# Sample attention with rows by sample in four column groups of the array, and loads, norm blocks and results in another order

## The diff under test

It has these parts.

1. **Sample attention by sample.** Rows are ordered 32 * bl + 16 * bh + head, for sample b = bl + 4 * bh. `Qm` has 32 columns for each sample (16 of them zeros), and four samples' matmuls go to four groups of 32 columns of the array and to four groups of 32 rows of the bank. Values the same, with `pTm` of 32 columns. `ksT` has four buffers instead of two, their halves copied by ACT and by DVE. The adds of the prompt's compressed outputs stand between the steps of the samples' softmax on DVE.
2. **Loads.** Page and compression loads follow all kv weight loads. Pages have eight buffers, and the second half of them and all of the values' pages stand ahead of or right behind the modulation weights.
3. **Compression.** Pair 16/17 has its products ahead of the compressed keys' second layer and its turns behind; pair 18/19 stands in the middle of `hidden(1)`.
4. **Norm blocks.** `mod_boundary` has another order, the 28 bias products all stand ahead of kv, the sample columns of `modulate` go behind tile 1, both `mods` of the gate go behind the reciprocal in `mean`, ACT's `rows` behind its `root`, and a Sqrt of one column (`warm`) stands ahead of each output projection.
5. **Output projection of attention.** ACT makes both first high halves of its weights ahead of the output copy.
6. **Results.** x is turned, copied and sent by halves of its columns.

```diff
@@ smask and tabr: rows by sample @@
-            if b != r % 8:
+            if b != r // 32 + 4 * (r // 16 % 2):
@@ SP: pages @@
             def cached_part(c, i):
-                for s in range(4):
-                    n = 8 * c + 4 * i + s
-                    if n >= 4:
-                        hold(sp, S["page_tr"], n - 3)
+                for s in range(4 * i, 4 * i + 4):
+                    if c == 1:
+                        sp.wait_ge(S["page_tr"], s + 1)
...
             for c, slot in enumerate(KV_SLOTS):
-                if c == 3:
-                    sp.wait_ge(S["hlo_ready"], 27)
-                    cached_part(0, 0)
-                    sp.wait_ge(S["w1_zero"], 1)
-                    cmp_weights(0)
-                    sp.dma_start(wg_raw[:, :, :], w_qg[:, :, 1024:1072]).then_inc(S["gate_w_in"], 16)
...
+            sp.wait_ge(S["hlo_ready"], 27)
+            cached_part(0, 0)
+            sp.wait_ge(S["w1_zero"], 1)
+            cmp_weights(0)
+            sp.dma_start(wg_raw[:, :, :], w_qg[:, :, 1024:1072]).then_inc(S["gate_w_in"], 16)
             sp.wait_ge(S["unit_done"], UBASE["q"])
+            cached_part(0, 1)
             mod_weights(16)
             mod_weights(17)
-            cached_part(0, 1)
             cached_part(1, 0)
+            cached_part(1, 1)
             sp.wait_ge(S["hid_done"], 1)
-            sp.wait_ge(S["cmp_done"], 1)
+            sp.wait_ge(S["pe_tr"], 1)
             cmp_weights(1)
-            cached_part(1, 1)
@@ PE: norm blocks @@
-                mod_product(q)
+                mod_product(q, range(4))
                 norm_sum(m)
+                mod_product(q, range(4, KT))
                 mod_product(q + 1)
                 mod_transpose(q)
-                mod_product(q + 2)
                 mod_transpose(q + 1)
+                mod_pair(q + 2)
                 if extra is not None:
                     extra()
-                mod_product(q + 3)
-                mod_transpose(q + 2)
-                norm_tiles(m + 1, range(4))
-                mod_transpose(q + 3)
-                norm_tiles(m + 1, range(4, KT))
+                norm_tiles(m + 1, range(KT))
...
-            block_bias(0, 12)
-            phase("kv", h_hi, h_lo, waits=[("hlo_ready", 9 * 2 + 2)],
-                  between=lambda k: block_bias(12 + 2 * k, 14 + 2 * k))
+            block_bias(0, 28)
+            phase("kv", h_hi, h_lo, waits=[("hlo_ready", 9 * 2 + 2)])
@@ PE: compression @@
+                    if c == 1 and r == 16:
+                        mod_pair(18)
                     last = mm(pn[:, 0:162], w1b[:, r, :], RT[:, :, r:2592:32], start=(r == 0), stop=(r == 31))
...
+            mod_product(16)
+            mod_product(17)
             pe.wait_ge(S["hid_act"], 1)
             mm(pnb[1][:, 0:160], w2b[:, 0, :], hx[:, :, :], start=True, stop=True).then_inc(S["cmp_done"], 1)
-            mod_pair(16)
+            mod_transpose(16)
+            mod_transpose(17)
@@ PE: keys of the samples @@
-            for b in range(NS + 1):
-                if b < NS:
-                    key_transposes(b)
-                if b >= 1:
...
-                    for gp in range(2):
-                        last = mm(s_old, Qm[:, gp, 128 * (b - 1):128 * b], ksT[(b - 1) % 2][:, gp, :],
-                                  start=(b == 1 and gp == 0), stop=(b == NS and gp == 1))
-                    last.then_inc(S["s_sc"], 1)
+            for bh in range(2):
+                for bl in range(4):
+                    key_transposes(4 * bh + bl)
+                pe.wait_ge(S["q_set"], 1)
+                for k, name in enumerate(("sk_sb_a", "sk_sb_v")):
+                    pe.wait_ge(S[name], 4 * bh + 4)
+                    for bl in range(4):
+                        b = 4 * bh + bl
+                        last = mm(s_old[32 * bl:32 * bl + 32, :], Qm[:, k, 32 * b:32 * b + 32], ksT[bl][:, k, :],
+                                  start=(b < 4 and k == 0), stop=(b >= 4 and k == 1))
+                last.then_inc(S["s_sc"], 1)
@@ PE: values of the samples, results @@
-                for j in range(4):
-                    last = mm(o_all, pTm[:, j, 128 * b:128 * b + 128], vld[b % 4][:, j, :], start=(b == 0 and j == 0), stop=False)
+                for j in range(4):
+                    for bl in range(4):
+                        last = mm(o_all[32 * bl:32 * bl + 32, :], pTm[:, j, 4 * bh + bl, :], vld[bl][:, j, :],
+                                  start=(bh == 0 and j == 0), stop=False)
...
-            pe.wait_ge(S["x_updated"], 9 * 4)
             for n in range(10):
+                kk, i = divmod(n, 5)
...
+                    pe.wait_ge(S["x_updated"], 9 * 3 + 4 * kk + k + 2)
@@ ACT @@
             def out_phase(name, m, second=False):
-                if name == "attn_out":
-                    split_hi(name, 0, 0)
-                    split_hi(name, 0, 1)
+                if m is not None:
+                    fn(warm[:, :], epst[:, :], ACT.Sqrt)
...
+                rows(16 + 2 * c, 18 + 2 * c)
                 act.wait_ge(S["hid_lin"], c + 1)
                 fn(hz[:, :, :], hy[:, :, :], ACT.Tanh, scale=math.sqrt(2.0 / math.pi)).then_inc(S["hid_tanh"], 1)
...
+            split_hi("attn_out", 0, 0)
+            split_hi("attn_out", 0, 1)
             act.wait_ge(S["sv_done"], NS + 1)
             fn(oR[:, :], pnb[0][:, 0:256], ACT.Copy).then_inc(S["oR_kept"], 1)
@@ DVE @@
             def mean(m, during=None):
-                if during is not None:
-                    mods(during, during + 1)
                 dve.wait_ge(S["rms_ready"], m + 1)
                 v.reciprocal(rstd[:, :], rstd[:, :]).then_inc(S["rs_ready"], 1)
+                if during is not None:
+                    mods(during, during + 2)
...
+            for b in range(NS):
+                dve.wait_ge(S["sk_tr"], b + 1)
+                if b >= 4:
+                    dve.wait_ge(S["s_sc"], 1)
+                v.tensor_copy(ksT[b % 4][:, 1, :], (pm[1], pu[0][:, 512:1024])[b % 2]).then_inc(S["sk_sb_v"], 1)
...
             v.tensor_scalar(smx[:, 0:3], smx[:, 0:3], -1.0, None, ALU.mult).then_inc(S["sS_bias"], 1)
+            add_compressed(range(3))
             dve.wait_ge(S["s_exp"], 1)
...
             last.then_inc(S["s_p"], 1)
+            add_compressed(range(3, 8))
@@ SP: results @@
+            for kk in range(2):
+                for i in range(4):
+                    sp.wait_ge(S["y_kept"], 5 * kk + i + 1)
+                    sp.dma_start(O["y_prompt"][0, 128 * i:128 * i + 128, 512 * kk:512 * kk + 512],
+                                 yt[:, i, 512 * kk:512 * kk + 512]).then_inc(S[f"y_out{kk}"], 16)
```

193 lines of the change are left out of this document (92 added, 101 removed).

## The computation

```python
def modulated_norm(x, c, w_mod, b_mod, g):
    shift, scale, gate = jnp.split(c @ w_mod + b_mod, 3, axis=-1)
    h = rmsnorm(x, g) * (1 + scale[:, None, :]) + shift[:, None, :]
    return h, gate[:, None, :]
# each of the four sub-layers:  x <- x + gate * rmsnorm(sublayer(h))

def shared_kv(x, c, past_kv, past_win, page_table, kv_mod_w, kv_mod_b, kv_norm_g, w_kv, cmp_pe, cmp_w1, cmp_w2):
    shift, scale = jnp.split(c @ kv_mod_w + kv_mod_b, 2, axis=-1)
    hk = rmsnorm(x, kv_norm_g) * (1 + scale[:, None, :]) + shift[:, None, :]
    kv = (hk @ w_kv).reshape(Bn, S, 6, N_KV, HEAD_DIM)   # k,v compressed, selected, window
    ...
def compress_blocks(rows, pe, w1, w2):                   # 32 rows to one, new and cached
    flat = ...                                           # 32 rows x 64 side by side, + pe
    return jax.nn.gelu(flat @ w1) @ w2
# attention, for each query row, head and branch:
    p = masked_softmax(q @ k.T + rel_bias[bucket(distance)], mask)
    o = gate_c * (p_c @ v_c) + gate_s * (p_s @ v_s) + gate_w * (p_w @ v_w)
```

## Baseline

| | |
|---|---|
| median of 3 runs | 1740.72 us (1730.84 to 1743.94) |
| the profiled execution | 1735.77 us |
| its span in the trace | 1734.0 us |
| mean granted TensorE clock | 0.954 |
| PE busy | 1580.2 us, 91% of the span |
| PEld / DVE / ACT / POOL busy | 82% / 45% / 36% / 12% |
| chain that ended last | PE 80%, DVE 6%, ACT 5%, DMA 3%, issue 3%, SPq 3% |
| of it line L773 (projections) | 62% |
| HBM traffic | 186.80 MB read, 10.45 MB written |

### Profiler output for the unedited kernel

How to read it: one execution, slowest core, us unless ns; L and a number is a source line. 1 busy time by engine, 2 the same in 40 slices (tenths; PEclk the granted TensorE clock), 3 DMA queues, 4 the chain that set the end, 5 groups by cost and what they waited for, 6 DMA issues and landing times.

```text
span 1734.0 us, 32662 instructions
## 1 busy us (share of the span) xinstructions
PE 1580.2 (91%) x12345; PEld 1418.6 (82%) x12345; DVE 778.9 (45%) x1381; ACT 617.0 (36%) x1085; POOL 200.7 (12%) x209
## 2 busy tenths in 40 slices
PE   5789998999999999899778999988898999999995
PEld 3689994999999999699557755554776999999994
DVE  2534425666236652612003266663036664266633
ACT  3423233433223332422114266652234433233322
POOL 0001121011001122000002200000220111011120
PEclk8899998999999999789889999998999999999997
DMA  8453356223323335343544011413382323233321
GB/s 298 150 167 92 91 183 229 61 87 104 101 73 91 91 113 173 111 112 110 175 131 100 13 26 26 159 32 94 114 310 72 96 86 113 71 91 89 112 71 55
DMA packets 269903, 193.81 MB, mean 112 GB/s; under 512 B 32714, under 2 KB 236794, under 8 KB 269676
## 3 DMA queue, kind: packets, MB, share of 16 engines
q1 hardware_dynamic: 267185, 184.38, 34.9%
q10 hardware_dynamic: 2634, 8.33, 1.4%
HBM read 186.80 MB, written 10.45 MB: 114 GB/s over the span
## 4 chain that ended last, share of the span: by engine, by line
PE 80%; DVE 6%; ACT 5%; DMA 3%; issue 3%; SPq 3%; ACTq 0%; POOL 0%; DVEq 0%
PE pu L773 62%; PE pm L967 2%; PE pn L891 2%; ACT Pb L1443 2%; PE pu L711 2%; PE pu L980 2%; PE pn L695 2%; DVE rstd L1620 1%; PE pu L957 1%; DMA w_raw<-in_a_w_in 1%; PE pu L991 1%; PE pu L723 1%; PE pu L1040 1%; DMA mw_z<-in_mod_w 1%; PE pn L957 1%
## 5 line engine op out<-in xcount | busy, mean ns | idle before, releaser
L773 PE MATMUL pu<-h_hi,w_hi 128*128 128x260 f32 x2240 | 460.6, 287 | 32.7 <-DVE h_lo L1640 16.8
L773 PE MATMUL pu<-h_hi,w_lo 128*128 128x260 f32 x2240 | 455.6, 285 | 0.0
L773 PE MATMUL pu<-h_lo,w_hi 128*128 128x260 f32 x2240 | 455.4, 285 | 0.0
L773 PEld LDWEIGHTS pu<-h_hi,w_hi 128*128 128x128 f32 x2240 | 349.5, 191 | 39.7 <-issue 14.5
L773 PEld LDWEIGHTS pu<-h_hi,w_lo 128*128 128x128 f32 x2240 | 350.0, 191 | 0.0
L773 PEld LDWEIGHTS pu<-h_lo,w_hi 128*128 128x128 f32 x2240 | 349.4, 191 | 0.0
L1666 DVE TENSOR_TENSOR w_lo<-w_raw,w_hi 128x1024 fp32r<-128x1024 f32 (+1 forms) x164 | 215.5, 1315 | 277.9 <-ACT w_hi L1129 229.8
L1129 ACT ACTIVATE w_hi<-w_raw 128x1024 fp32r<-128x1024 f32 (+1 forms) x158 | 175.9, 1117 | 71.2 <-PE pu L773 65.4
L773 PE MATMUL pu<-act_hi,w_hi 128*128 128x260 f32 x832 | 167.8, 283 | 0.1
L773 PE MATMUL pu<-act_hi,w_lo 128*128 128x260 f32 x832 | 167.7, 283 | 0.0
L773 PE MATMUL pu<-act_lo,w_hi 128*128 128x260 f32 x832 | 167.6, 283 | 0.0
(11 more groups left out here) (309 smaller groups left out, 1644.3 us busy)
## 6 DMA issues: line engine op xcount, KB each, us to landing
w_raw<-in_ffn_w_up SPq DMA_DIRECT2D x88, 512.0 KB, 3.8
mw_z<-in_mod_w SPq DMA_DIRECT2D x14, 2048.0 KB, 13.1
w_raw<-in_ffn_w_down SPq DMA_DIRECT2D x32, 704.0 KB, 4.6
w_raw<-in_a_w_in SPq DMA_DIRECT2D x24, 512.0 KB, 3.8
mw_w<-in_mod_w SPq DMA_DIRECT2D x6, 2048.0 KB, 11.5
mw_h<-in_mod_w SPq DMA_DIRECT2D x4, 2048.0 KB, 11.0
w_raw<-in_w_kv SPq DMA_DIRECT2D x12, 512.0 KB, 4.1
w_raw<-in_a_w_out SPq DMA_DIRECT2D x8, 512.0 KB, 3.7
```

The costliest lines, as they stand in the source:

```text
L773: last = mm(pu[slot][:, PSO + HALF * c:PSO + HALF * (c + 1)], w[:, k, :], h[:, k, HALF * c:HALF * (c + 1)], start=(k == 0 and w is w_hi[s] ...
```

## Expected

TensorE is busy in the projection loops, so the change touches the seams: 2.0 - 0 + 10.6 + 14.0 + 7.5 + 4.3 = 38.4 us, giving 1697.4 from the profiled execution or 1702.3 from the median; predicted 1699, range 1684 to 1714.

## Measured

Run time went down by 2.9%.

The changed kernel takes 1688.48 us in the median of three runs (1686.86 to 1690.52), against 1740.72 (1730.84 to 1743.94) before: a ratio of 0.9713, 95% interval 0.965 to 0.9777, **faster**. Its profiled execution has a span of 1686.7 us at a mean granted clock of 0.962, before 1734.0 at 0.954. The forecast was 1699 with a range of 1684 to 1714. The sum gave 38.4 us from one execution to the other; the two traces differ by 47.3.

The account below looks back on a forecast made before the run.

Parts of the forecast that it names:

- 15.5 us to the hidden products: Compression: hidden(0) starts 15.5 us after kv's end instead of 22, a gain of 6.5.
- 10.0 between the halves: Compression: second pages start 10.0 us behind the end of hidden(0) instead of 11.9, a gain of 2.0.
- 14.0 in all: Pages and compression: gains of 6.5, 2.0, 6.6 and -1.1 us, together 14.0.
- 10.6 forecast: Ahead of kv: the 28 bias products in one block, 10 at 0.2 and 18 at 0.48, take 10.6 us.
- No gain: Norm blocks without extra work: the same TensorE work stands behind the last landing, so the new order gives 0.
- 2.7 us loss ahead of kv: Norm block ahead of kv: `kept_rows` goes behind the landing, turns at half clock; it ends 2.7 us later.
- Modulate: Sample part of modulate moves between tiles 1 and 2: 0.5 us gained at each place, 2.0 in all.
- Keys: Sample attention: narrow key matmuls save array time, but loads bind; compressed rows' turns start 1.3 us earlier.
- the softmax: Sample attention: adds interleaved with softmax take 13.6 us instead of 18.8 to the first value product, a gain of 5.2.
- The first rival: Sample attention: loads don't bind, another 10 us for keys and 6 for values go: 1683 us; chance 0.07.
- groups apart: Sample attention: the column groups don't overlap, about 13 us less gain: 1712 us; chance 0.05.
- cold-seams rival: First kv unit at 1.2 GHz, longer norm block and cold sample stage take 12 us: 1711 us; chance 0.12.

Follow-up runs that it names:

- The two undoing experiments: Changed kernel with 16 of 28 bias products back between kv's k steps: 1703.41 us; with first-half page and compression loads back among kv weight loads: 1699.33 us.
- the control: The changed kernel itself, unaltered, run and profiled a second time beside the follow-up runs: 1692.05 us, ratio 0.9739.
- the last kernel: Changed kernel plus separate key and value buffers, two tile sums ahead of the fourth product, seven tiles updated before the third modulation row: 1662.44 us.

## Review

### Why the prediction was right, and where it was off

- **Compression, the mechanism right, the tenth luck.** 15.5 us to the hidden products were forecast, 15.2 came; 10.0 between the halves, 10.7 came; 14.0 in all, 14.0 came, with the gates' modulate, for which another 0.5 was forecast. The terms were off by more than the sum: from stage to stage the gains are 6.8, 1.1, 5.7 and 0.4 us, forecast 6.5, 2.0, 6.6 and -1.1. And the second execution took 95.3 instead of 97.9, by the clock: there the turns of the pair took 1.69 us and the second pages followed 8.7 behind the hidden products. By the 2.66 us for a table switch of the Trainium skill (ScalarE: Activation LUTs, What ACT_TABLE_LOAD costs) the 10.0 would have been 11.4. The row of the load says 1.28, the row copy ahead of it ends 0.02 before its start, and the Tanh starts 0.01 behind it (829.29): no drain on this path. The 0.7 above the forecast come from the turns of the pair, 3.21 at the lower clock where 1.9 was put; the other terms were 0.6 shorter together. No run puts this part of the change back, so what each of its moves is worth is read from the traces, not shown.
- **kv, right.** The stages of the sum hold one by one: bias products 10.05 (10.6 forecast), no stall, eleven units at full pace. The two undoing experiments give 8.4 and 6.9 us, together 15.3 against 14.4 in the two traces; against the control, whose kv is 1.5 shorter, they give 9.9 and 8.4.
- **Norm blocks: the mechanism right for two blocks, the size off.** "No gain" by the order holds (old and new order within 0.3 us in two blocks, 1691.7 against 1692.1 in all). The step that failed is the 2.7 us loss ahead of kv: `kept_rows` took 0.7 behind the landing, and the products stayed at full clock there. The block came out 1.4 shorter in the first trace and 0.5 longer in the control. The profile of before was taken as if its clock, low behind each landing, were part of the program. Runs of one program show both. Two readings were wrong as well: the fourth product at 703.98 starts behind `kept_rows`, with no rest, and not at a landing; and in the third block of before VectorE's updates were the bound, not TensorE's work behind the landing.
- **Modulate: 0.9 each instead of 0.5.** From the reciprocal's start to the last tile's products it is 16.0 us instead of 16.7 ahead of feed-forward 0; where the other 0.2 lie wasn't traced.
- **Sample attention, nearly right, for the given reason.** 6.5 instead of 7.5 (the prediction's own times, 1231.39 and 1223.6, give 7.8). Keys gave 0.3 (1.3 forecast), the softmax 5.5 (5.2), and the rest of the stage 0.6. The bound is SP's queue and the landings, not the array, and last of all the split of the output weights, which the prediction had at 1221, 2.6 ahead of the next stage; it was 2.6 ahead (1183.20 and 1185.76). The first rival (all array time comes off) is ruled out by 13.52 us of rest, and "groups apart" by 1.93 us for sixteen matmuls. The 3.07x that the prediction names stands in the Trainium skill (TensorE: Matmul & The Clock Gate, Measured speedup vs the span model) for four row tiles, and these are column tiles. No run has the new stage with 128 columns, so what the narrow matmuls alone are worth is open.
- **Results: 5.2 instead of 4.3.** 3.6 come back when the turns wait for all of x; the other 1.5 go with the output buffers, for which the sum had no term.
- **The sum.** 38.4 against 47.3 in the traces. Of the 8.9 between them, 4.1 are the block ahead of kv; 4.5 were won in the first block and 4.9 lost in the third, mostly by clock; the start had 1.8, q and prompt attention 1.7, modulate and the output projection 1.2, results 0.9 more than forecast, kv 1.1 more, sample attention 1.0 and compression with gates 0.5 less. In the control the start (264.9) and q and prompt attention (231.3) show no gain, so that these 3.5 us are one execution's. Against medians, before at 1737 and the changed kernel at 1688 to 1692, the gain is 45 to 49 us, still more than forecast. The range held. The cold-seams rival did not occur as a whole.

### What to carry to other kernels

When buffers come free is part of an operation's price: two value groups with 2.66 us more each left the stage unchanged, while buffers of their own, with no matmul less, took 15 us off it. What ends a stage can be the queue that loads for the next one. A short stage that alternates between arrays and landings should be costed as queue, landing, and then the work behind the landing, at both clock levels. Before a difference of a few us in such a stage is given to an order of instructions, the same program should be profiled twice.

### What the runs showed of the hardware that was not expected

- The rest ahead of the fourth product and the product's time in the three norm blocks of the fourteen traces: with 2.82 us of rest it took 1.95 (2.4 GHz) in one trace and 3.65 (1.2 GHz) in another, and from 1.88 to 3.58 us both levels occur, in 22 blocks. In all ten blocks with 3.91 us and more it took at least 3.21. In the nine blocks of the three kernels that put matmuls into the rest, with 1.44 us and less, it took 1.95 or 1.96. (One block, that ahead of kv in the kernel before, has no rest there.)
- Two neighbours in one column group overlap as well as two in different ones (1.95 against 1.92 us for eight), four in a row don't (4.59 against 1.93 for sixteen). The pairs were scores of 512 columns and the fours values of 256, so width may have a part in it.
- The same sample stage took 66.9 to 67.6 us in seven traces and, at a lower clock in its middle, 71.4 in an eighth.
- From the first load of the output weights to the next stage's first product it took 12.1 to 12.5 us in twelve traces, whatever the value matmuls took in between, and 14.3 in the last kernel's.
